# Splitting all of Wv ahead of rstd, scaling h slice by slice, and loading seven conv tiles ahead of the bias, in an eight-core decoder trunk

## The diff under test

There are five edits. (1) ScalarE writes `wv_hi` of K tiles 3 to 7 before it makes rstd, and (2) VectorE `wv_lo` of the same tiles before it waits for rstd. (3) VectorE scales the keys of bank 2 first, then h, with one signal for each K tile, then the keys of banks 3, 0 and 1; the first q tile waits for one K tile of h at a time, the other tiles of h for nothing, and the waits on `keys_scaled` follow the new order. (4) SP issues c1, u1, b1 and c2 before it waits for the end of qt and issues the bias. (5) The first qt step waits for all four keys in place of two.

```diff
+KEYS_ORDER = (2, 3, 0, 1)
...
-            for n in range(NJ, NJ + 3):
+            for n in range(NJ, NJ + 7):
                 load_w(n)
             sp.wait_ge(qt_full, 2 * KT)
             sp.dma_start(bias[:], bias_d).then_inc(bias_in, 16)
             sp.wait_ge(cleared, FIRST_CLEARED + 1)
             sp.dma_start(halo_prob[0:HALO * LOT, :], halo_bias_d).then_inc(halo_in, 16)
-            for n in range(NJ + 3, NJ + 7):
-                load_w(n)
...
             act.activation(sum_hi, sq_near[:, 0, :], ACT.Copy).then_inc(ss_hi_made, 1)
-            split_wv(3)
+            for k in range(3, KT):
+                split_wv(k)
             act.wait_ge(consts, ALL_CONSTS)
             act.wait_ge(ss_full, 1)
             rsqrt(rstd[:, 0:NEAR], banks[4][:, 0:NEAR], rstd_ready, eps[:, 0:1])
-            for k in range(4, KT):
-                split_wv(k)
...
-            split_wv(3)
+            for k in range(3, KT):
+                split_wv(k)
             dve.wait_ge(rstd_ready, 1)
-            for k in range(KT):
-                ins = dve.scalar_tensor_tensor(out=h_own[:, k, :], in0=x_near(k)[:, NEAR - WIDE:NEAR], scalar=g1[:, k:k + 1],
-                                               in1=rstd[:, NEAR - WIDE:NEAR], op0=ALU.mult, op1=ALU.mult)
-            ins.then_inc(h_own_ready, 1)
-            for j in range(NJ):
+            def scale_keys(j):
                 dve.wait_ge(k_full, j + 1)
                 dve.tensor_tensor(keys[:, j, :], banks[j][:, 0:NEAR], rstd[:, 0:NEAR], ALU.mult).then_inc(keys_scaled, 1)
-            for k in range(4, KT):
-                split_wv(k)
+
+            scale_keys(KEYS_ORDER[0])
+            for k in range(KT):
+                dve.scalar_tensor_tensor(out=h_own[:, k, :], in0=x_near(k)[:, NEAR - WIDE:NEAR], scalar=g1[:, k:k + 1],
+                                         in1=rstd[:, NEAR - WIDE:NEAR], op0=ALU.mult, op1=ALU.mult).then_inc(h_own_ready, 1)
+            for j in KEYS_ORDER[1:]:
+                scale_keys(j)
...
-                        pe.wait_ge(keys_scaled, bank + 1)
+                        pe.wait_ge(keys_scaled, KEYS_ORDER.index(bank) + 1)
...
+                    elif use == ("p", "q", 0):
+                        pe.wait_ge(h_own_ready, k + 1)
...
-                    pe.wait_ge(h_own_ready, 1)
...
-                        pe.wait_ge(keys_scaled, 2)
+                        pe.wait_ge(keys_scaled, NJ)
```

## The computation

```python
h = rmsnorm(x, norm1_g)                     # x * rstd * g
q, k, v, gate_b, gate_c, u = split(h @ w_in)   # six parts of 512 columns
attn = dilated_attention(q * 64 ** -0.5, k, v) # 8 heads of 64, three dilated causal windows, ALiBi
y = gate_b * causal_dwconv(gate_c * u)
x = x + concat(group_rmsnorm(attn), group_rmsnorm(y)) @ w_out
h = rmsnorm(x, norm2_g)
x = x + conv_glu_ffn(h)                     # 1024 -> 2 * 2816, conv of width 3, silu gate, -> 1024
out = rmsnorm(x, final_norm_g)
```

## Baseline

| | us |
|---|---|
| median of 3 runs (275.18 to 275.42) | 275.39 |
| the profiled execution | 275.67 |
| its span, slowest core (core 3) | 273.5 |
| spans of the 8 cores | 270.6 to 273.5 |
| PE busy | 257.0 (94%) |
| DVE busy | 164.4 (60%) |
| ACT busy | 107.8 (39%) |

### Its profile

One profiled execution on the slowest core, in us unless ns is written; L12 is line 12 of the kernel. 1 busy time (PEld: TensorE's weight loads), 2 busy tenths in 40 slices (PEclk: granted clock), 3 DMA queues, 4 the chain that ended last, 5 costly groups with the idle time before them and its releaser, 6 DMA issues.

```text
span 273.5 us, 5510 instructions; the slowest of 8 cores (270.6 to 273.5 us)
## 1 busy us (share of the span) xinstructions
PE 257.0 (94%) x2184; PEld 238.2 (87%) x2184; DVE 164.4 (60%) x438; ACT 107.8 (39%) x247; POOL 13.2 (5%) x45
## 2 busy tenths in 40 slices
PE   8698399998999999999999999999999999999992
PEld 8595279987988999889898999999999999999981
DVE  2566905983571652426333259998777777777772
ACT  2666304784252252325333342442323324223253
POOL 6000204300000000000000000000000000000000
PEclk9999869999999999999999999999999999999997
DMA  6999999149999029999403994899999999734001
GB/s 149 288 279 354 326 299 326 72 133 260 317 317 374 11 101 283 316 313 368 161 12 106 287 335 188 273 256 323 348 326 347 328 276 320 286 87 146 0 0 77
DMA packets 17240, 64.05 MB, mean 234 GB/s; under 512 B 1920, under 2 KB 2496, under 8 KB 16704
## 3 DMA queue, kind: packets, MB, share of 16 engines
q1 hardware_dynamic: 16928, 63.25, 72.2%
q10 hardware_dynamic: 288, 0.46, 0.4%
HBM read 63.18 MB, written 0.52 MB: 233 GB/s over the span
## 4 chain that ended last, share of the span: by engine, by line
PE 80%; DVE 6%; ACT 5%; DMA 4%; SPq 3%; issue 1%; DVEq 0%; ACTq 0%
PE bank L1079 43%; PE bank L1220 8%; PE bank L1155 5%; PE bank L1007 5%; PE bank L1008 5%; PE bank L1009 5%; DMA wv_raw<-in_wv 4%; PE bank L1240 3%; ACT q_turned L627 3%; SPq L419 2%; PE bank L1194 1%; DVE h_own L795 1%; PE bank L1148 1%; DVE sq_far L893 1%; PE bank L1235 1%
## 5 line engine op out<-in xcount | busy, mean ns | idle before, releaser
L1079 PEld LDWEIGHTS bank<-h_norm,w_late 128*128 128x128 f32 x384 | 45.0, 190 | 1.0
L1079 PE MATMUL bank<-h_norm,w_late 128*128 128x130 f32 x384 | 45.2, 274 | 0.0
L1079 PE MATMUL bank<-h_own,w_first 128*128 128x130 f32 (+1 forms) x224 | 27.1, 278 | 0.2 <-DVE c_sb L863 0.2
L1079 PEld LDWEIGHTS bank<-h_own,w_first 128*128 128x128 f32 x224 | 25.9, 190 | 1.0 <-DVE c_sb L863 0.4
L614 ACT ACTIVATE act_z<-z_g 128x128 f32<-128x128 f32 x22 | 6.8, 309 | 49.4 <-DVE z_g L824 49.4
L765 DVE TENSOR_TENSOR wd_lo<-wd_raw,wd_hi 128x1024 fp32r<-128x1024 f32 x21 | 25.6, 1219 | 0.0
L576 ACT ACTIVATE wd_hi<-wd_raw 128x1024 fp32r<-128x1024 f32 x22 | 22.9, 1042 | 0.0
L1079 PE MATMUL bank<-h_norm,w_first 128*128 128x130 f32 x192 | 22.5, 274 | 0.0
L1079 PEld LDWEIGHTS bank<-h_norm,w_first 128*128 128x128 f32 x192 | 22.2, 190 | 0.3
L1220 PE MATMUL bank<-far_T,x_far 64*128 64x256 f32 (+2 forms) x192 | 21.5, 382 | 0.0
L1220 PEld LDWEIGHTS bank<-far_T,x_far 64*128 64x128 f32 x192 | 19.2, 186 | 2.0
(11 more groups left out here) (203 smaller groups left out, 436.4 us busy)
## 6 DMA issues: line engine op xcount, KB each, us to landing
w_late<-in_wb SPq DMA_DIRECT2D x35, 512.0 KB, 12.2
wd_raw<-in_wd SPq DMA_DIRECT2D x22, 512.0 KB, 10.5
w_first<-in_wa SPq DMA_DIRECT2D x14, 512.0 KB, 13.9
w_first<-in_wb SPq DMA_DIRECT2D x13, 512.0 KB, 13.7
x_far<-in_xk SPq DMA_DIRECT2D x2, 1536.0 KB, 17.1
wv_raw<-in_wv SPq DMA_DIRECT2D x4, 512.0 KB, 11.8
w_turned<-in_wt SPq DMA_DIRECT2D x1, 2048.0 KB, 21.5
w_extra<-in_wb SPq DMA_DIRECT2D x4, 512.0 KB, 8.8
```

The costliest lines, as they stand in the source:

```text
L1079: ins = pe.matmul(p, tile[:, k, :], rhs(k), start=first and k == ks[0], stop=last and k == ks[-1])
```

## A guess before measuring

TensorE's idle and slow-clock time was taken as the bound. Core 7: `w_turned` landing 41.3 + 0.1 + clock 1.5 + 225.4 from qt = 268.3, with time around the span 270.5; less part of 0.3, 270.4 us, range 268.9 to 272.6.

## Measured

New time over old: 0.987, so faster.

The changed kernel took 271.78 us in its profiled execution, against 275.67. The ratio of the two kernels is 0.987, with an interval of 0.985 to 0.990: 3.5 us of 275.4, between 2.7 and 4.3. (Two executions of 293.5 and 293.6 us, in which two cores of one die were granted less clock throughout, are left out of the ratio.) The three that count took 270.83, 271.78 and 273.14; so the changed kernel scatters more than the one before, which stayed between 275.18 and 276.43.

What follows compares the result with a forecast made beforehand.

Steps and rivals of the forecast that it cites:

- The splits: Value matmuls: with Wv hi and lo parts made before rstd, the 4.7 us wait and 2.9 us of slow clock go: 7.5 us.
- Slices, order, signals: h and keys ahead of the q tiles: slices and new order worth nothing, hidden by value matmuls; seven added signals cost 0.
- `w_turned` as the next gate: First qt step: `w_turned` lands at 41.3 to 42.1, so TensorE waits some 1.2 to 2.5 us there.
- The rates: Load queue from 20.5 to 41.0: slices were given as 326, 299 and 326 GB/s, 317 on average.
- The sum at 358 GB/s: Loads up to `w_turned`: 6.5 MB would take 18.2 us in place of 20.5, landing 2.3 us earlier.
- The clock in the new wait: Ahead of qt: a wait of 1.3 us keeps 2.4 GHz, one of 2.5 may lose it; price 0 to 3.0, taken as 1.5.
- on leading cores only: Start of qt: the 1.5 us for a lost clock was charged only to cores that are ahead, such as core 7.
- my first rival: Ahead of qt: clock lost on a core whose `w_turned` comes late, or for the whole length seen: 273.0 us; chance 0.10.
- a fall after 2.2 us: TensorE idling on core 7 before the change: the granted clock fell at about 28.26, 2.2 us after the idle began.
- qt itself: Start of qt to the end: taken as unchanged after the change, 225.4 to 225.6 us on three cores.
- The bias: First logits: the bias, behind four early tiles, comes 0.6 to 1.5 us late; cost taken as 0, bounds 0 to 1.
- the slack of 3.9: Softmax: first probabilities are made by 70.28, TensorE asks for them at 74.23, 3.9 us later.

Runs made afterwards that it cites:

- The splits alone: Kernel before with only edits 1 and 2 (hi and lo parts of Wv K tiles 3 to 7 made ahead of rstd): ratio 0.983 (0.979 to 0.987).
- the rest alone: Changed kernel with the splits of K tiles 4 to 7 put back behind rstd, h and the keys: ratio 1.005 (1.001 to 1.008).
- The halves: Changed kernel with the `w_turned` load cut in two, each with its own signal: ratios 0.982 and 0.977 to the kernel before; 293.0 us on another chip.
- second group: Four runs on one chip, kernel before 298.5 us: changed kernel 293.2, `w_turned` in two halves 293.0, the same with bias first 293.0, filler matmuls ahead of qt 295.7.
- third group: Four runs on another chip, kernel before 292.1 us: `w_turned` in two halves 0.977, also bias first 0.981, bias issued later 1.026, `w_turned` issued later 0.984.
- the late bias: Changed kernel with the bias issued behind the first x_far load instead of at the end of qt: ratio 1.026 (1.021 to 1.032) to the kernel before.
- work in the wait: Changed kernel with 14 small matmuls between the q tiles and the wait for `w_turned`: 295.7 us, 2.5 us slower than the changed kernel.

## Afterwards

### Why the prediction was right, and where it was off

Forecast 270.4, range 268.9 to 272.6; measured 271.78 in the profile, and 0.9873 x 275.42 = 271.9 by the ratio. Direction and range held, though one of the three executions that count (273.14) lies above the range, and so did the mechanism but for one step, the cores on which the clock is lost. Point by point:

- **The splits.** Right. rstd starts 0.3 us later, all value matmuls run on at 0.23 us, and 7.5 us go. The splits alone gave 0.983, the rest alone 1.005.
- **Slices, order, signals: nothing.** Right. h and keys are done 1.2 us before TensorE has finished the values on core 5, and no q tile waits.
- **`w_turned` as the next gate.** Right, shown by opening it and by moving it. The landings went from 40.6 to 42.8; I had taken 42.1 as the latest and expected the cores within about 1 us of each other, and they are 2.1 apart. That is 0.7 us of the miss.
- **The rates.** I had also misread: the slices from 20.5 to 41.0 show 354, 326 and 299 GB/s, 326 on average and not 317. The sum at 358 GB/s carries the same error: 6.7 MB would take 18.7 us, and `w_turned` would land 1.8 and not 2.3 us earlier. Likewise the slice from 54.7 to 61.6, which I gave as 260 and more, shows 133; the 260 is that of the next.
- **The clock in the new wait.** That a wait of over 2 us can lose the clock was right, and its price came out (9.78 - 8.11 = 1.67 us, 1.53 on core 5, for an assumed 1.5), but the 1.5 was only the middle between 0 and 3.0, so that it fits this well is luck. The step that failed is where I put it: "on leading cores only". Core 5 did not lead, it came to qt at 40.3; its `w_turned` was late, so that it waited 2.63 us and lost the clock as well. The two costs fell on the same core, in the direction of my first rival, with half its price. In numbers: core 5 has 42.8 + 0.1 + 1.5 + 225.2 = 269.6, for a forecast of 268.3 on the slowest core. The rule behind it, a fall after 2.2 us, came from one core, and the same trace had others that speak against it: core 0 of the kernel before idles from 27.5 and still has 1.00 between 30 and 31, 3.5 us later.

```profile
30.00:31.00 1.00, 0.00 (x0) 0.00 (x0) 1.00 (x4) 0.00 (x0) 0.00 (x0) 1.00 0.93 266
```

- **qt itself** was mis-sized by 0.45: I kept the 8.56 us of before, but it takes 8.11 where TensorE waited first. This works the other way and hid part of the two misses above. Without the wait VectorE is still adding the far squares when qt starts, up to 49.4 on core 3 before, and begins to drain qt only then, 1.3 us after qt has started, against 0.8 where TensorE waited; the trace shows 0.18 us of it as a wait. The halves, where no core at 1.00 waits, show 8.56 again.
- **The bias** was 0 to 2.9 us late, not 0.6 to 1.5, and cost nothing, as the slack of 3.9 said. The slack is a little smaller once the later blocks are counted: a bias up to 3.2 us late is free, one of 3.6 cost 0.3 us on one core and nothing on another.

What stays open: by how much the halves beat the changed kernel when all eight cores have the full clock. Four cores of the second group say 1.5 us, between 0.4 and 2.5; by the medians of that group the two are equal, and no group had eight cores at a granted clock of 1.00. Open is also what decides whether a wait of 2 to 3 us loses the clock.

### What to carry to other kernels

When a wait on the path is removed, look for the load that the next stage needs and ask when it lands; if that does not move, the gain ends there. Then ask what the engine does in the new wait: here 2 to 3 us of idling cost up to 1.7 us more through the clock, and both went when the load was cut so that the first steps need only its first half. A term that belongs to each core by itself must be added up core by core with the worst arrival, not given to those where it first comes to mind.

### What the runs showed of the hardware that I had not expected

- How long TensorE idled did not decide alone whether it lost the clock. In the changed kernel 2.20, 2.25, 2.41, 2.63, 2.73 and 2.88 us lost it, 1.89 and 3.38 did not. In the third group, from a clock of 0.81, 1.85 us lost it (core 7 with `w_turned` one load later, 0.55 in the 2 us behind the wait), and 2.85 us did not (core 1 with the late bias, 0.94).
- Between the two x_far loads the bias of 1.6 MB took up to 16 us from issue to landing, against 9.5 in the kernel before. The Trainium skill, "DMA: Bandwidth & Descriptors" (Queues, rings and completion order), says that completion is not first in, first out for one issuing engine. No run here shows that: `w_turned` behind a load of 386 KB landed 1.05 us later on average, near the 1.2 that the load takes at 320 GB/s, though the landings scatter by 2 us over the cores of one kernel.
- The granted clock differed within a die: cores 4 and 5 had 1.00 while 6 and 7 had 0.81 (second group, work in the wait).
